# Delta inverse of a two-layer hybrid block: first transposition on VectorE, inner products of 32 columns

## Chip, cores and metric

One NeuronCore of one Trainium2 chip runs the whole program in a single launch. The metric is the device time of one execution in microseconds (us); the lower, the better. All inputs and all arithmetic of the part that the change touches are float32.

## What is computed

The reference runs two layers over 256 context tokens and 256 latent tokens of width 1024: a mixer of four parallel branches, then a dense SwiGLU (layer 0) or eight experts with the two best taken (layer 1). The change lies in one branch, the gated delta rule, which works in chunks of 64 tokens, for 4 heads and in two directions (forward, and over the flipped tokens):

```python
m = jnp.where(strict, jnp.einsum("nbhid,nbhjd->nbhij", kb, kc) * decay, 0.0)
eye = jnp.eye(C, dtype=m.dtype)
t_inv = jnp.linalg.solve(eye + m, jnp.broadcast_to(eye, m.shape))
u = t_inv @ (vc * bc[..., None])
w = t_inv @ (kb * jnp.exp(G)[..., None])
```

With C = 64, `eye + m` is a triangular 64x64 matrix with ones on its diagonal. There are 8 chunks (512 tokens) x 4 heads x 2 directions = 64 such matrices in each layer, and `t_inv` holds their inverses.

## The kernel before

**The inverse.** It is built by doubling. A matrix of 2x2 blocks has an inverse that can be read off: the entries below the diagonal change sign. From blocks of size z one gets blocks of 2z by adding, below the diagonal, -X M X, where X is the inverse so far and M the matrix. The kernel starts with the 2x2 blocks (`first_inverse`) and runs LEVELS = 5 levels, v (or q) = 0 to 4, for z = 2 to 32.

**Tiles.** `X`, `XT` (its transpose) and `M` are each 128 partitions x 4 groups x 8 x 64 columns in `arena`. A group g is a direction dr = g // 2 and one of two heads of a pair; the two halves of the partitions (`rows[0]`, `rows[1]`) hold two chunks. So one group is 128x512 elements, one direction 128x1024. `bank[0]` to `bank[7]` are the eight PSUM banks, each 128x512. `XTpairs` is another view of XT; `T1pairs` holds the masked inner products. `changing(x, v, second)` picks, of every 2z columns, the first or second z: the columns that a level changes, half of all.

**One level of one direction.** On TensorE `level_in` runs `inner_products` (L1196: 32 matmuls of 64x64 quadrants, M with XT into two banks) and `inverse_transposes` (L582: XT by the identity, 8 transposes of 128x128, which ScalarE's L1946 copies to X). VectorE's `masked_inner` (L2861) multiplies the two banks by a mask and writes T1. TensorE's `level_out` runs `outer_products` (L1206: 32 matmuls, X with the changing columns of T1, 32 columns each) and VectorE's `updated` (L2871) subtracts the result from the changing columns of XT. A float32 matmul of this kind leaves two matmul and two weight-load records in the profile, a transpose one of each.

**Ahead of the levels.** ScalarE makes the decays (L1931, L1932). GpSimd multiplies them by beta (L2242, signal `gd_Eb`) and by a mask, which makes the raw first X (L2246, signal `gd_Xp`), later the causal decays (L2249) and the scaled queries, keys and values (L2261 and on). TensorE's `token_products` (L1169, signal `gd_kk`) puts the products of keys into banks 2 and 3. VectorE takes means of another branch (L2807 to L2810, `retention_means`), then multiplies the banks by the raw X (`first_inverse`, L2834) and by the decays (`with_keys`, L2825, which gives M). TensorE's `first_transposes` multiplies X by the identity in quadrants (L1176 with `consts`), and VectorE's `first_transposed` (L2840) adds the unit matrix to what comes out and writes XT, signal `gd_XT`. `first_level` makes TensorE's inner products wait for `gd_XT`, for M and for the decays.

**What sets the order.** The order of each engine is that of the code; engines meet by semaphores alone. In each level TensorE runs level_in of direction 0, the outer products of direction 1 of the level before, the outer products of direction 0, and level_in of direction 1. VectorE runs the mask of direction 0, the update of direction 1 of the level before, the update of direction 0 and the mask of direction 1, and in level 0 the first inverse of direction 1 stands in place of the update of direction 1. After the levels follow the u and w products (L1176 with `ring`, L1271) and the scan over the chunks.

## Time and profile before

| what | value |
|---|---|
| time, median of 3 executions | 2138.18 us (2135.0 to 2138.61) |
| the profiled execution: its time | 2136.34 us |
| the profiled execution: its span | 2134.5 us |
| TensorE matmuls busy | 2067.6 us, 97% of the span, 14,758 records |
| VectorE busy | 1566.1 us, 73% |
| ScalarE busy | 1147.7 us, 54% |
| GpSimd busy | 143.4 us, 7% |
| granted clock of TensorE over the span | 0.997 |

How to read the rows below: PE is TensorE's matmuls, PEld its weight loads, DVE is VectorE, ACT is ScalarE, POOL is GpSimd, PEq and DVEq their sequencers. L1196 is line 1196 of the kernel. A timeline row has its start, its length, the engine, the line, the operation, what is written and read, and how often in a row; merged rows run from the first start to the last end. In brackets stands how long the engine was idle before it and what ended this; "issue" means that nothing the profile shows was waited for.

### The profile page before, as it was taken

How to read it: one execution, taken by the hardware profiler on the slowest of the kernel's cores; microseconds unless marked ns; L12 is line 12 of the kernel's file. 1: busy time of each engine (PE TensorE's matmuls, PEld its weight loads, DVE VectorE, ACT ScalarE, POOL GpSimd, SP SyncE). 2: the span in 40 equal slices, each digit the busy share in tenths (PEclk: the TensorE clock that was granted, in tenths of full speed). 3: DMA queues.
4: the chain of work that ended last, by engine and by line, in shares of the span. 5: the costliest groups of instructions: out<-in, count | busy, mean ns of one | idle time of the engine just before them, and what ended most of it. 6: DMA issues, size and time to landing. Idle time of an engine off the chain costs nothing. (4 is left out here: it accounts for less than half of the span.)

```text
span 2134.5 us, 35847 instructions
## 1 busy us (share of the span) xinstructions
PE 2067.6 (97%) x14758; PEld 1716.1 (80%) x14758; DVE 1566.1 (73%) x2161; ACT 1147.7 (54%) x1541; POOL 143.4 (7%) x118
## 2 busy tenths in 40 slices
PE   8999899999999999998998999999999999999997
PEld 5887787888888888877877899788888888888886
DVE  4546765889567555447566667699999999999998
ACT  4253443333432222234644345588888888888886
POOL 0013520000000000000035100100000000000000
PEclk9999999999999999999999999999999999999999
DMA  6700034454155544413000544599999999999995
GB/s 264 266 26 2 3 122 158 178 217 173 65 222 195 199 189 193 171 62 116 23 1 4 218 179 158 211 395 384 372 383 374 396 377 385 377 378 383 372 421 198
DMA packets 68485, 470.12 MB, mean 220 GB/s; under 512 B 7712, under 2 KB 8672, under 8 KB 14048
## 3 DMA queue, kind: packets, MB, share of 16 engines
q1 hardware_dynamic: 62464, 441.62, 53.5%
q10 hardware_dynamic: 4704, 21.98, 2.6%
q0 software_dynamic: 1152, 4.19, 0.5%
q8 instruction: 119, 1.95, 0.4%
q14 instruction: 46, 0.38, 0.0%
HBM read 455.15 MB, written 12.62 MB: 219 GB/s over the span
## 5 line engine op out<-in xcount | busy, mean ns | idle before, releaser
L2476 DVE TENSOR_TENSOR wsp_l<-ring,wsp_h 128x1024 fp32r<-128x1024 f32 x528 | 643.0, 1224 | 48.3 <-ACT wsp_h L1585 13.0
L1585 ACT CAST wsp_h<-ring 128x1024 fp32r<-128x1024 f32 x528 | 554.8, 1053 | 136.3 <-PE bank L729 80.7
L727 PE MATMUL bank<-wsp_h,xTs_h 128*128 128x512 f32 x704 | 278.6, 396 | 1.4 <-DVE wsp_l L2476 0.7
L729 PE MATMUL bank<-wsp_h,xTs_l 128*128 128x512 f32 x704 | 274.5, 390 | 0.0
L728 PE MATMUL bank<-wsp_l,xTs_h 128*128 128x512 f32 x704 | 274.3, 390 | 0.0
L2106 ACT CAST dsp_h<-ring 128x1024 fp32r<-128x1024 f32 x66 | 69.2, 1048 | 244.3 <-PE bank L1460 172.7
L3084 DVE TENSOR_TENSOR dsp_l<-ring,dsp_h 128x1024 fp32r<-128x1024 f32 x66 | 80.9, 1225 | 145.5 <-ACT dsp_h L2106 145.2
L1353 PE MATMUL bank<-u_hi,gsp_h 128*128 128x512 f32 (+1 forms) x512 | 174.1, 340 | 0.0
L1353 PE MATMUL bank<-u_hi,gsp_l 128*128 128x512 f32 (+1 forms) x512 | 172.1, 336 | 0.0
L1353 PE MATMUL bank<-x_lo,gsp_h 128*128 128x512 f32 (+1 forms) x512 | 172.0, 336 | 0.0
L2382 DVE SCALAR_TENSOR_TENSOR products<-ring,cond_rows 128x1024 bf16<-128x1024 f32 x128 | 156.5, 1223 | 5.0 <-DVE dsp_l L3084 0.5
L727 PEld LDWEIGHTS bank<-wsp_h,xTs_h 128*128 128x128 f32 x704 | 132.2, 188 | 29.4 <-issue 1.8
L729 PEld LDWEIGHTS bank<-wsp_h,xTs_l 128*128 128x128 f32 x704 | 132.2, 188 | 28.5
L728 PEld LDWEIGHTS bank<-wsp_l,xTs_h 128*128 128x128 f32 x704 | 132.3, 188 | 26.2
L1460 PE MATMUL bank<-x_hi,dsp_h 128*128 128x512 f32 (+1 forms) x376 | 141.3, 376 | 0.4 <-PE bank L1405 0.4
L1460 PE MATMUL bank<-x_lo,dsp_h 128*128 128x512 f32 (+1 forms) x376 | 141.2, 375 | 0.0
L1460 PE MATMUL bank<-x_hi,dsp_l 128*128 128x512 f32 (+1 forms) x376 | 141.2, 375 | 0.0
L2578 DVE TENSOR_TENSOR ring_lo<-ring,win_hi 128x1024 fp32r<-128x1024 f32 x44 | 56.3, 1279 | 100.1 <-ACT win_hi L1743 93.1
L582 PEld LDWEIGHTS bank<-consts,arena 128*128 128x128 f32 x678 | 76.2, 142 | 41.7 <-issue 22.5
L744 PE MATMUL bank<-wsp_h,hTs_h 128*128 128x512 f32 x349 | 109.3, 394 | 0.0
L744 PE MATMUL bank<-wsp_l,hTs_h 128*128 128x512 f32 x349 | 107.9, 390 | 0.0
L744 PE MATMUL bank<-wsp_h,hTs_l 128*128 128x512 f32 x349 | 107.9, 390 | 0.0
(400 smaller groups left out, 4098.4 us busy)
## 6 DMA issues: line engine op xcount, KB each, us to landing
ring<-in_moe_tiles_dram SPq DMA_DIRECT2D x264, 1024.0 KB, 7.1
ring<-in_ada_tiles_dram SPq DMA_DIRECT2D x48, 1024.0 KB, 4.8
ring<-in_ffn_tiles_dram SPq DMA_DIRECT2D x33, 1024.0 KB, 6.9
ring<-in_gate_tiles_dram SPq DMA_DIRECT2D x32, 1024.0 KB, 6.9
ring<-in_in_tiles_dram SPq DMA_DIRECT2D x22, 1024.0 KB, 4.9
arena<-in_branch_tiles_dram ACTq DMA_DIRECT2D x8, 1024.0 KB, 7.5
ring<-in_out_tiles_dram SPq DMA_DIRECT2D x8, 1024.0 KB, 4.8
x_rows<-arena SPq DMA_DIRECT2D x1, 3584.0 KB, 16.4
```

Of the source, the lines that this page charges most:

```text
L582: return pe.transpose(dst, src, ident)
L727: pe.matmul(o, xTs[0][:, kk, :], whi[:, k, :], start=(kk == 0), stop=False)
L728: pe.matmul(o, xTs[0][:, kk, :], wlo[:, k, :], start=False, stop=False)
L729: mm = pe.matmul(o, xTs[1][:, kk, :], whi[:, k, :], start=False, stop=(kk == KD - 1))
L744: mm = pe.matmul(bank[4 + hf][:, :], hTs[x][:, f, :], wsp[w][:, g % 4, 512 * hf:512 * (hf + 1)], start=(f == 0 and x == w == 0), stop=(f = ...
L1353: mm = pe.matmul(bank[b + m][:, lo:TOK], gsp[q % 3][w][:, n:n + P], x[:, k, lo:TOK], start=(k == 0 and i == 0), stop=(k == KD - 1 and i == 2))
L1460: mm = pe.matmul(bank[4 * (c % 2) + 2 * j + m][:, c0:c1], dsp[w][:, q % 3, n:n + P], x[:, c0:c1], start=(begins and k == 0 and i == 0), st ...
L1585: act.copy(wsp[0][:, g % 4, :], half_slot(MOE0, g)).then_inc(s.gq_o.up, 1)
L2106: act.copy(dsp[0][:, q % 3, :], half_slot(n, q % 2)).then_inc(g_whi.up, 1)
L2382: link(v.scalar_tensor_tensor(products[:, :], half_slot(n, b), 1.0, cond_rows[:, a, :], ALU.mult, ALU.mult, accum_out=mod_dots[:, part, 2 ...
L2476: v.tensor_tensor(wsp[1][:, g % 4, :], half_slot(MOE0, g), wsp[0][:, g % 4, :], ALU.subtract).then_inc(s.gq_pt.up, 1)
L3084: v.tensor_tensor(dsp[1][:, q % 3, :], half_slot(FFN_SLOT[q // 2], q % 2), dsp[0][:, q % 3, :], ALU.subtract).then_inc(g_wlo.up, 1)
```

## The change

The change has two parts.

1. TensorE's `first_transposes` is gone. `first_transposed(dr)` on VectorE now transposes the X of a whole direction, 128x1024, in 32x32 blocks straight into XT (the first X has entries only within 2x2 blocks on the diagonal, so transposing the 32x32 blocks where they stand is enough), waits for its own result, and adds the unit matrix to XT in place, for two groups. `with_keys` now stands ahead of `first_inverse` in both directions, and with it the wait for `gd_kk`; `first_inverse(1)` stands behind the first mask.
2. `inner_products` multiplies M by the changing columns of XT alone, 32 in place of 64, and writes them closely packed: 256 columns of each bank. `masked_inner` multiplies these 256 by the columns of the mask that belong to them (`kept`) and writes the closely packed `T1half`, which `outer_products` reads as it stands.

```diff
-        XTpairs, T1pairs = (area(at, 4 * NT, 2, CH) for at in (A_GQ + 2048, A_TR + 2048))
+        XTpairs = area(A_GQ + 2048, 4 * NT, 2, CH)
+        T1half = area(A_TR + 2048, 4 * NT, 2, CH // 2)
...
-                def first_transposes(dr):
-
-                    pe.wait_ge(*s.gd_Xv(dr + 1))
-                    for g in (2 * dr, 2 * dr + 1):
-                        block_products(4 + g, X[:, g], None).then_inc(s.gd_xt.up, 1)
-
-                def inner_products(dr):
+                def inner_products(dr, v):
 
                     for n in range(8):
                         g, u = 2 * dr + n // NT, n % NT
                         for c, k in ((0, 0), (1, 1), (0, 1), (1, 0)):
-                            mm = pe.matmul(bank[2 * dr + c][rows[k], CH * n:CH * (n + 1)], M[rows[c], g, 2 * u + k, :],
-                                           XT[rows[c], g, 2 * u + k, :], start=True, stop=True)
+                            mm = pe.matmul(bank[2 * dr + c][rows[k], CH // 2 * n:CH // 2 * (n + 1)], M[rows[c], g, 2 * u + k, :],
+                                           changing(XTpairs[rows[c], 8 * dr + n, k:k + 1, :], v, 1 - dr)[:, 0],
+                                           start=True, stop=True)
                     mm.then_inc(s.lv_mm1.up, 1)
...
-                            right = T1pairs[rows[k], 8 * dr + n, c:c + 1, :]
                             mm = pe.matmul(bank[2 * dr + k][rows[c], at], X[rows[k], g, 2 * u + c, :],
-                                           changing(right, v, 1 - dr)[:, 0], start=True, stop=True)
+                                           T1half[rows[k], 8 * dr + n, c, :], start=True, stop=True)
...
-                first_transposes(0)
                 for v in range(LEVELS):
                     level_in(0, v)
                     if v:
                         level_out(1, v - 1)
-                    else:
-                        first_transposes(1)
                     level_out(0, v)
...
                 def with_keys(g):
 
+                    v.wait_ge(*s.gd_kk(1))
                     v.wait_ge(*s.gd_Eb(g + 1))
...
-                def first_transposed(g):
-
-                    v.wait_ge(*s.gd_xt(g + 1))
-                    v.tensor_tensor(XT[:, g], bank[4 + g][:, :].rearrange("p (x n) -> p x n", n=CH), eye,
-                                    ALU.add).then_inc(s.gd_XT.up, 1)
+                def first_transposed(dr):
+
+                    def flat(x):
+
+                        return x[:, 2 * dr:2 * dr + 2].rearrange("p g x n -> p (g x n)")
+
+                    v.wait_ge(*s.gd_Xv(dr + 1))
+                    v.transpose(flat(XT), flat(X)).then_inc(s.gd_xt.up, 1)
+                    v.wait_ge(*s.gd_xt(dr + 1))
+                    for g in (2 * dr, 2 * dr + 1):
+                        v.tensor_tensor(XT[:, g], XT[:, g], eye, ALU.add).then_inc(s.gd_XT.up, 1)
...
                 retention_means()
-                first_inverse(0)
                 for g in range(2):
                     with_keys(g)
-                    first_transposed(g)
-                first_inverse(1)
+                first_inverse(0)
+                first_transposed(0)
                 def masked_inner(dr, q):
 
                     v.wait_ge(*s.lv_mm1(2 * q + dr + 1))
+                    z = 2 ** (q + 1)
+                    kept = gmask(dr, 3 + q).rearrange("p x (s h z) -> p x s h z", h=2, z=z)[:, :, :, 1 - dr, :]
                     for c in range(2):
-                        v.tensor_tensor(T1pairs[:, 8 * dr:8 * dr + 8, c, :],
-                                        bank[2 * dr + c][:, :].rearrange("p (x n) -> p x n", n=CH),
-                                        gmask(dr, 3 + q), ALU.mult).then_inc(s.lv_T1.up, 1)
+                        v.tensor_tensor(T1half[:, 8 * dr:8 * dr + 8, c, :].rearrange("p x (s z) -> p x s z", z=z),
+                                        bank[2 * dr + c][:, 0:BW].rearrange("p (x s z) -> p x s z", x=8, z=z),
+                                        kept, ALU.mult).then_inc(s.lv_T1.up, 1)
...
                         for g in (2, 3):
                             with_keys(g)
-                            first_transposed(g)
+                        first_inverse(1)
+                        first_transposed(1)
```

How this moves VectorE's instructions is seen in layer 0, from the end of `retention_means` to the first update and mask of direction 1. Before (L2834 first_inverse, L2825 with_keys, L2840 first_transposed, L2861 mask, L2871 update):

```order
L2810 TENSOR_TENSOR ring<-ring,small 128x256 x4
L2834 TENSOR_TENSOR arena<-bank,arena 128x512 x2
L2825 TENSOR_TENSOR arena<-bank,ring 128x512
L2840 TENSOR_TENSOR arena<-bank,halfc 128x512
L2825 TENSOR_TENSOR arena<-bank,ring 128x512
L2840 TENSOR_TENSOR arena<-bank,halfc 128x512
L2834 TENSOR_TENSOR arena<-bank,arena 128x512 x2
L2861 TENSOR_TENSOR arena<-bank,halfc 128x8x64 x2
L2825 TENSOR_TENSOR arena<-bank,ring 128x512
L2840 TENSOR_TENSOR arena<-bank,halfc 128x512
```

With the change (lines are those of the changed kernel: L2818 with_keys, L2827 first_inverse, L2837 the transposition, L2840 the unit matrix, L2861 mask, L2871 update):

```order
L2802 TENSOR_TENSOR ring<-ring,small 128x256 x4
L2818 TENSOR_TENSOR arena<-bank,ring 128x512 x2
L2827 TENSOR_TENSOR arena<-bank,arena 128x512 x2
L2837 STREAM_TRANSPOSE arena<-arena 128x1024
L2840 TENSOR_TENSOR arena<-arena,halfc 128x512 x2
L2861 TENSOR_TENSOR arena<-bank,halfc 128x8x32 x2
L2818 TENSOR_TENSOR arena<-bank,ring 128x512 x2
L2827 TENSOR_TENSOR arena<-bank,arena 128x512 x2
L2837 STREAM_TRANSPOSE arena<-arena 128x1024
L2840 TENSOR_TENSOR arena<-arena,halfc 128x512 x2
```

The addition of the unit matrix reads `arena` where it read a bank, and the mask of direction 0 has moved ahead of the first inverse of direction 1.

On TensorE the same place, from the key products (L1169) to those with the queries, reads before:

```order
L1169 MATMUL bank<-arena 64x64 x32
L1117 MATMUL bank<-gs,consts 128x512
L1119 MATMUL bank<-ring,consts 128x512
L1176 MATMUL bank<-consts,arena 64x64 x32
L1196 MATMUL bank<-arena 64x64 x32
L582 MATMUL bank<-consts,arena 128x128 x8
L1176 MATMUL bank<-consts,arena 64x64 x32
L1206 MATMUL bank<-arena 64x32 x32
L1196 MATMUL bank<-arena 64x64 x32
L582 MATMUL bank<-consts,arena 128x128 x8
L1169 MATMUL bank<-arena 64x64 x32
```

and with the change (L1170 key and query products, L1191 inner, L583 transposes, L1201 outer):

```order
L1170 MATMUL bank<-arena 64x64 x32
L1118 MATMUL bank<-gs,consts 128x512
L1120 MATMUL bank<-ring,consts 128x512
L1191 MATMUL bank<-arena 64x32 x32
L583 MATMUL bank<-consts,arena 128x128 x8
L1201 MATMUL bank<-arena 64x32 x32
L1191 MATMUL bank<-arena 64x32 x32
L583 MATMUL bank<-consts,arena 128x128 x8
L1170 MATMUL bank<-arena 64x64 x32
```

The two rows of 32 products with `consts` are gone, and all else stands in the order it had. In the levels behind, the number of rows and of matmuls is the same as before.

## Rows read from the trace of the kernel before

**Rows 1.** The page: busy time, share of the span and instructions of each engine.

```profile
PE 2067.6 (97%) x14758; PEld 1716.1 (80%) x14758; DVE 1566.1 (73%) x2161; ACT 1147.7 (54%) x1541; POOL 143.4 (7%) x118
```

**Rows 2.** Busy time by stretch (records): PE, PEld, DVE, ACT, POOL; clock, DMA share, GB/s.

```profile
251.50:289.90 38.40, 33.56 (x1340) 30.48 (x1342) 23.96 (x46) 13.01 (x24) 17.30 (x15) 1.00 0.02 5
...
1141.60:1180.30 38.70, 32.12 (x1299) 29.12 (x1301) 21.93 (x47) 12.22 (x24) 17.42 (x15) 1.00 0.02 4
```

**Rows 3.** Waits of layer 0, 251.5 to 290: us in total, times, longest us.

```profile
PEld bank L1196 <- issue: 4.6, 7, 1.9
...
PEld bank L1206 <- DVE arena L2861: 1.5, 4, 1.0
PE bank L1206 <- ACT arena L1946: 1.1, 2, 0.8
```

**Rows 4.** The timeline of layer 0 where level 1 ends.

```profile
262.44 0.34 PE L1196 MATMUL bank<-arena 64*64 64x64 f32 x5 [1.80 <-issue]
```

**Rows 5.** The DMA view of 251 to 291 us, 40 slices; the page's queues.

```profile
GB/s 0 16 0 0 0 16 0 0 0 16 0 0 0 16 0 0 16 0 0 0 16 0 0 16 0 0 0 16 0 0 0 16 0 0 16 0 0 0 16 0
```

```profile
q8 instruction: 119, 1.95, 0.4%
```

**Rows 6.** The timeline, layer 0: sizes that the terms are taken from.

```profile
236.53 1.22 DVE L2807 TENSOR_REDUCE small<-ring 128x16 f32<-128x1024 f32 x1
...
287.88 1.05 PEld L1206 LDWEIGHTS bank<-arena 64*64 64x64 f32 x64 [1.03 <-DVE arena L2861]
...
263.73 1.02 PEld L1196 LDWEIGHTS bank<-arena 64*64 64x64 f32 x64 [0.17 <-issue]
265.23 1.28 DVE L2861 TENSOR_TENSOR arena<-bank,halfc 128x512 f32<-128x512 f32 x2
267.05 0.75 DVE L2871 TENSOR_TENSOR arena<-arena,bank 128x256 f32<-128x256 f32 x2 [0.54 <-PE bank L1206]
```

**Rows 7.** The timeline of layer 0 ahead of the levels.

```profile
240.28 1.29 DVE L2834 TENSOR_TENSOR arena<-bank,arena 128x512 f32<-128x512 f32 x2
241.49 0.68 DVE L2825 TENSOR_TENSOR arena<-bank,ring 128x512 f32<-128x512 f32 x1
...
244.76 1.16 PE L1196 MATMUL bank<-arena 64*64 64x64 f32 x64 [1.06 <-DVE arena L2840]
...
250.76 0.68 DVE L2840 TENSOR_TENSOR arena<-bank,halfc 128x512 f32<-128x512 f32 x1
...
251.49 1.16 PE L1196 MATMUL bank<-arena 64*64 64x64 f32 x64 [0.60 <-DVE arena L2840]
```

**Rows 8.** The same place in layer 1.

```profile
1128.77 1.16 PE L1169 MATMUL bank<-arena 64*64 64x64 f32 x64
...
1130.59 1.29 DVE L2834 TENSOR_TENSOR arena<-bank,arena 128x512 f32<-128x512 f32 x2 [1.16 <-POOL arena L2246]
...
1133.22 1.05 POOL L2242 TENSOR_TENSOR ring<-ring,gs 128x512 f32<-128x512 f32 x1 [1.77 <-ACT ring L1932]
...
1135.06 1.16 PE L1196 MATMUL bank<-arena 64*64 64x64 f32 x64 [1.06 <-DVE arena L2840]
...
1141.66 1.16 PE L1196 MATMUL bank<-arena 64*64 64x64 f32 x64 [0.60 <-DVE arena L2840]
```

**Rows 9.** The timeline of VectorE, 161 to 167 us, beside GpSimd.

```profile
161.59 1.06 DVE L2430 TENSOR_TENSOR arena<-arena,consts 128x128 f32<-128x128 f32 x1
...
162.78 1.25 DVE L2432 TENSOR_TENSOR arena<-arena,consts 128x128 f32<-128x128 f32 x1
163.95 0.28 DVE L2433 TENSOR_TENSOR arena<-arena,consts 128x128 f32<-128x128 f32 x1
```

**Rows 10.** The timeline of GpSimd in layer 0, 244 to 255 us.

```profile
244.18 2.28 POOL L2246 TENSOR_TENSOR arena<-ring,halfc 128x512 f32<-128x512 f32 x2
...
246.41 4.52 POOL L2249 TENSOR_TENSOR ring<-ring,halfc 128x512 f32<-128x512 f32 x4
...
250.88 3.78 POOL L2261 TENSOR_TENSOR arena<-arena,gs 128x1024 f32<-128x1024 f32 x2
```

More of the change, by code:

```diff
@@ L84 @@
            "rt_tp": "gq_tp", "rt_T": "gq_T", "rt_yt": "gq_yt", "rt_y": "gq_y", "rt_rs": "gq_rs",
-           "u_mm": "gd_D", "u_ok": "gd_E", "qt_mm": "gd_M", "qt_ok": "gd_Eb", "gd_A": "gd_xt", "w_ok": "gd_ng", "w_mm": "gd_Xv",
+           "u_mm": "gd_D", "u_ok": "gd_E", "qt_mm": "gd_M", "qt_ok": "gd_Eb", "w_ok": "gd_ng", "w_mm": "gd_Xv",
            "rt_iv": "l2_ok"}
@@ L96 @@
     "cT_mm": 8, "cT_ok": 8, "l2_p": 4, "l2_sq": 1, "l2_rs": 1, "l2_ok": 1, "qk_mm": 4, "qk_ok": 4, "gl_mm": 1, "gl_ok": 1, "gl_e": 1,
-    "gd_ng": 2, "gd_D": 4, "gd_E": 4, "gd_Eb": 4, "gd_Em": 1, "gd_kk": 2, "gd_M": 4, "gd_Xp": 2, "gd_Xv": 2, "gd_xt": 4, "gd_XT": 4,
+    "gd_ng": 2, "gd_D": 4, "gd_E": 4, "gd_Eb": 4, "gd_Em": 1, "gd_kk": 2, "gd_M": 4, "gd_Xp": 2, "gd_Xv": 2, "gd_xt": 2, "gd_XT": 4,
     "gd_A": 4, "gd_R": 1, "gd_q": 2, "gd_k": 1, "qt_mm": 4, "qt_ok": 4,
@@ L1176, in block_products @@
                         mm = pe.matmul(bank[b][rows[c], CH * x:CH * (x + 1)], left[rows[c], x, :],
-                                       ident[rows[c], rows[c]] if right is None else right[rows[c], x, :], start=True, stop=True)
+                                       right[rows[c], x, :], start=True, stop=True)
                     return mm
@@ L1235, in level_in @@
                         first_level(dr)
-                    inner_products(dr)
+                    inner_products(dr, v)
                     inverse_transposes(2 * dr, v)
                     inverse_transposes(2 * dr + 1, v)
-                first_transposes(0)
                 for v in range(LEVELS):
```

## Prediction

> **What bounds the kernel now.** I read the page first: TensorE is busy 97% of the span [rows 1], and the other engines are waited for only in places, so what counts is how much later or earlier TensorE gets through the two inverse stages (one per layer). The view by stretches shows how small they are: from the first product with the identity to the last inner level, 241.6 to about 290 us in layer 0, and 1131.9 to 1180 us in layer 1. All the rest of the kernel is the same code before and after, and a delay in these stretches has nothing behind it that would take it up, since TensorE has hardly any idle time anywhere.
>
> Next, what the levels wait for. The waits list shows TensorE idle on "issue", which is a wait for nothing that the profile knows, several times and by up to 1.9 us [rows 3]; one such case in the timeline: in the middle of the inner products TensorE stands still for 1.80 us and goes on, on the same line, at 262.44 [rows 4]. The DMA view tells what it is. Between 251 and 291 us the only traffic is queue q8 "instruction", 11 packets (the slices of 1 us with 16 GB/s), one every 3.7 us without a break [rows 5]. Over the whole span q8 brings 119 packets and 1.95 MB, 16 KB each [rows 5], and TensorE has 2 x 14,758 records [rows 1], 248 for each packet, so q8 is TensorE's own program, some 256 instructions to a packet. The stretch 251.5 to 289.9 holds 1,340 + 1,342 TensorE records, 10.5 packets' worth, in 38.4 us: 3.66 us for 256. In layer 1 it is 1,299 + 1,301 in 38.7 us: 3.8 us for 256 [rows 2]. 64 weight loads with their 64 matmuls take only 1.02 us when nothing stops them [rows 6], so 256 instructions could pass in 2.1 us. **The levels run at the pace at which the program is fetched**, not at that of VectorE or of the products, and the fetch of one block seems to start only when the one before is used up.
>
> **The change, part by part**, by the profiled execution: 2136.3 us, which is 1.8 us under the median of the three runs (2138.18, from 2135.0 to 2138.6) and within their spread.
>
> (a) *Inner products of 32 columns instead of 64.* Outer products already move 32 columns, and 64 of their records take the time that 64 of the inner take: 1.05 and 1.02 us of weight loads [rows 6]. The number of instructions is the same. Cost and gain: nothing. The strided reading of XT moves from T1 and was paid before.
>
> (b) *masked_inner of 256 elements instead of 512.* A pair costs 1.28 us now; a pair of 256 with one operand in PSUM (L2871) costs 0.75 [rows 6]. There are 20 pairs, so VectorE has 20 x 0.53 = 10.6 us less work. In levels 1 to 4 I cost this at nothing: TensorE's next block comes when it comes, and where TensorE does wait at the last outer products of layer 0, it is for ScalarE's copy of X (L1946), which is late by itself [rows 3]. If the fetch were not there, this cover would be gone; that is the third rival.
>
> (c) *The 64x64 products with the identity go.* Each of the four calls per layer is 16 matmuls, 64 records with the weight loads, so one packet per layer. This would be worth 3.7 us per layer if the fetch were already the limit where they stand. It isn't: at 244.76 and 251.49 TensorE waits for VectorE's L2840, 1.06 and 0.60 us [rows 7]. Here too nothing is gained, and what counts is **when VectorE hands over XT**.
>
> (d) *VectorE's new order, direction 0.* VectorE is free at 240.28. Then: two with_keys 1.2, two first_inverse 1.2 (the pitch of the same operations in [rows 7]: 240.28 to 241.49 for two). The transposition of 128x1024 is in no row; its nearest is a reduction of 128x1024 with one SBUF input, 1.22 us (L2807) [rows 6], and I take that. The bound above is twice as much, 2.4 (two such passes), the bound below 0.68, which 512 elements take [rows 7]. Two waits of VectorE for itself 0.1 each, two additions 1.3. That ends at 245.4 and TensorE starts its inner products at 245.5, against 244.76: +0.7. In layer 1 VectorE now sits idle until 1130.59 for GpSimd's X (L2246); with_keys fills that gap from 1130.0, when the key products (L1169) are done, and inner starts at 1135.2 against 1135.06: +0.1 [rows 8].
>
> (e) *Direction 1.* From the start of inner(0) to that of inner(1) VectorE has, in series: inner products 1.2 (it waits for them), mask 0.65, with_keys 1.2, first_inverse 1.2, transposition 1.25, additions 1.3, and about 0.3 of signals: 7.1 us. So inner(1) starts at 252.6 and 1142.3, against 251.49 and 1141.66 [rows 7, 8]. Before, the same stretch took 6.7 and 6.6. Together with (d): **+1.1 and +0.6 us**. The update of direction 0 stands behind the additions, TensorE's level 1 behind that update, so nothing catches up; from there on the fetch paces both kernels, with blocks cut at the same places, since exactly one packet was taken out.
>
> (f) *The additions of eye now read SBUF twice, beside GpSimd.* At 161 to 164 us VectorE works on two SBUF operands beside GpSimd: 128x128 takes 0.28 us, or 1.06 and 1.25 when it has to sit out a GpSimd operation, and mostly only the first of two does. L2840 with its bank operand takes its 0.68 at 250.76 while GpSimd goes from L2249 to L2261, so an operand in PSUM spares it this [rows 7, 9, 10]. GpSimd works without a gap from 244.18 on (L2246 and L2249 1.1 us each, L2261 1.9) and from L2242 at 1133.22 on [rows 8, 10]. So each of the four pairs of additions waits between 0 and 1.2 us, and the later ones up to 1.9 if they meet L2261. Following the rows in time: pair 1 asks at 244.2, just when L2246 starts, 1.1; pair 2 asks at about 252.5 within L2261, 1.1; in layer 1 pair 1 meets the end of L2242, 0.4, pair 2 the end of L2249, 0.4. Sum 3.0, bounds 0 and 6.
>
> Sum: +1.7 from the order, +3.0 from GpSimd, 4.7 us. On the profiled execution that is 2141.0; on the median 2142.9. The four times known average 2137.0, so I set **2142.0**.
>
> The Trainium skill speaks twice here. "Runtime: NRT & Kernel Launch", section "Instruction fetch mechanics", says that instructions are refilled in blocks of 16 KiB (256 instructions) and that crossing a boundary is mostly hidden, because dispatch is slower than the fill. The trace agrees on the block (16 KB packets, one for some 250 records) and speaks against "hidden": 3.7 us per block against 2.1 of work. By that rule, (b) would count in full and the sum would be between -4 and -7; it is the third rival. "GPSIMD Engine Reference", section "Key points", says that GpSimd shares its SBUF interfaces with VectorE and contends with operations that run in a two-port mode or have two SBUF inputs. By that, the additions wait and the transposition, with one input, does not; if it does, that is the second rival.
>
> **Rivals.** *First, no meeting with GpSimd:* the additions slip into gaps. For it: an operation right behind one that waited passes at 0.28 beside a working GpSimd (L2433) [rows 9]. Against: GpSimd has no gaps once it is going. Then +1.7 stands alone: 2139.5. *Second, the transposition is dear:* it takes 2.4 us, or waits for GpSimd like the additions. Four times 1.2 on the same path: 2142 + 4.8 = 2146.8. Nothing in the trace excludes it, since no transposition is in it. *Third, faster:* VectorE paces the levels after all. For it: TensorE's outer products wait for L2861 in four places, up to 1.0 us [rows 3]. It decides from the point where TensorE's idle "issue" time before a block is not the fetch but the tail of a wait for VectorE, and then each halved mask shortens its level: 16 pairs x 0.53 = 8.5 us in levels 1 to 4 against the 1.7 to 4.7 lost ahead (where the masks of level 0 are counted already), 2138.2 - 3.8 to - 6.8, near 2133. Against it: the packets' steady 3.7 us, which doesn't change when the level's own waits do.
>
> **How the numbers follow.** Forecast (the loop keeps the pace of the fetch, XT 1 to 4 us later per layer) 0.48; first rival 0.22; second 0.20; third 0.08; something unseen 0.02. 0.2% is 4.3 us, about what a measurement can tell: above 2142.5 is slower, below 2133.9 faster. The forecast lies just under that line, so I split it nearly in half, 0.26 to 0.22; the first rival is no change, the second slower, the third faster or close to it. Same 0.26 + 0.22 + 0.02 = 0.50, slower 0.22 + 0.20 = 0.42, faster 0.08. The range: below, the first rival less the runs' own spread, 2136.5; above, the second, 2147.5.
>
> **What the profile after would show.** Right: q8 packets still one per 3.7 us through levels 1 to 4, and the distance from inner(1) of level 0 to the first u product within 0.5 us of the present one in either layer; inner(0) at about 4.5 to 6.5 us after VectorE's last L2810 in layer 0; masks at 0.41 us with VectorE more idle; additions of over 1 us beside GpSimd. Wrong: levels shorter than now by several tenths each (third rival), additions all at 0.68 (first), a transposition over 1.5 us (second).

## The result and the profile after

| | before | after |
|---|---|---|
| median | 2138.18 us (2135.0 to 2142.49, 5 executions) | 2153.99 us (2149.04 to 2156.87, 5 executions) |
| profiled execution: time, span | 2136.34, 2134.5 us | 2156.87, 2155.0 us |
| granted clock of TensorE over the span | 0.997 | 0.982 |

The ratio is 1.0064, with a 95% interval of 1.0052 to 1.0075: slower by 11 to 16 us, where the forecast was 2142.0 and the range ended at 2147.5. (The prediction gave "slower" 0.42 and "the same" 0.50.) The profiled execution is the slowest of the five; its clock is 0.982, that of the others 0.984 to 0.988. So its rows show the mechanisms a little larger than the median does.

The page after, busy time of the engines (against [rows 1]), and its queue of instructions (against [rows 5]):

```profile
span 2155.0 us, 35347 instructions
...
PE 2080.6 (97%) x14502; PEld 1728.2 (80%) x14502; DVE 1567.1 (73%) x2165; ACT 1147.9 (53%) x1541; POOL 147.3 (7%) x118
...
q8 instruction: 117, 1.92, 0.4%
```

TensorE has 256 matmul records fewer and is yet busy 13.0 us longer; VectorE has 10.6 us less in its masks and yet is not less busy (four transpositions take 5 us and the longer additions 7); GpSimd, whose code is the same, is busy 3.9 us longer. Each of the three is a lead. Two packets fewer came through q8, as said.

The view by stretches of the kernel after (columns as in [rows 2]); before, the clock was 1.00 in both inverse stages:

```profile
234.00:246.10 12.10, 7.44 (x117) 4.76 (x112) 10.90 (x15) 5.51 (x10) 8.07 (x8) 0.96 0.00 1
246.10:256.30 10.20, 5.76 (x136) 5.19 (x136) 8.10 (x10) 1.17 (x2) 10.20 (x8) 0.50 0.01 2
256.30:300.00 43.70, 39.09 (x1407) 36.05 (x1409) 20.55 (x48) 13.20 (x24) 16.43 (x14) 0.89 0.02 4
300.00:320.00 20.00, 17.97 (x341) 15.23 (x336) 9.33 (x28) 5.50 (x10) 6.35 (x3) 0.83 0.70 274
1150.00:1160.00 10.00, 5.76 (x136) 5.19 (x136) 7.88 (x10) 1.17 (x2) 10.00 (x8) 0.50 0.01 2
1160.00:1206.00 46.00, 40.10 (x1409) 37.26 (x1412) 19.79 (x51) 12.35 (x24) 15.98 (x14) 0.85 0.02 4
```

The clock column also shows 0.83 to 0.89 in the stretches behind: there it was at half again, from 306.7 to 313.5 us for example, where the scan begins.

The timeline of layer 0 shows what TensorE did before (against [rows 7, 10]):

```profile
241.24 1.28 DVE L2827 TENSOR_TENSOR arena<-bank,arena 128x512 f32<-128x512 f32 x2
242.55 1.25 DVE L2837 STREAM_TRANSPOSE arena<-arena 128x1024 f32<-128x1024 f32 x1
243.83 2.25 DVE L2840 TENSOR_TENSOR arena<-arena,halfc 128x512 f32<-128x512 f32 x2
243.94 3.16 POOL L2238 TENSOR_TENSOR arena<-ring,halfc 128x512 f32<-128x512 f32 x2
246.14 1.93 PE L1191 MATMUL bank<-arena 64*64 64x32 f32 x64 [4.70 <-DVE arena L2840]
...
248.00 1.97 PE L583 MATMUL bank<-consts,arena 128*128 128x128 f32 x8
248.14 0.75 DVE L2861 TENSOR_TENSOR arena<-bank,halfc 128x256 f32<-128x256 f32 x2 [2.05 <-PE bank L1191]
...
251.31 1.25 DVE L2837 STREAM_TRANSPOSE arena<-arena 128x1024 f32<-128x1024 f32 x1
251.52 4.21 POOL L2253 TENSOR_TENSOR arena<-arena,gs 128x1024 f32<-128x1024 f32 x2
252.59 3.67 DVE L2840 TENSOR_TENSOR arena<-arena,halfc 128x512 f32<-128x512 f32 x2
...
256.32 1.93 PE L1191 MATMUL bank<-arena 64*64 64x32 f32 x64 [3.65 <-DVE arena L2840]
```

and of layer 1 (against [rows 8]):

```profile
1142.70 1.16 PE L1170 MATMUL bank<-arena 64*64 64x64 f32 x64
...
1147.79 2.51 DVE L2840 TENSOR_TENSOR arena<-arena,halfc 128x512 f32<-128x512 f32 x2
...
1156.81 3.68 DVE L2840 TENSOR_TENSOR arena<-arena,halfc 128x512 f32<-128x512 f32 x2
...
1160.54 1.93 PE L1191 MATMUL bank<-arena 64*64 64x32 f32 x64 [3.66 <-DVE arena L2840]
```

Three things can be seen. The transposition takes 1.25 us. The pairs of additions (L2840) take 2.25, 3.67, 2.51 and 3.68 us, where two such operations alone would take 1.3: 6.9 us of waiting over the four. GpSimd's operations beside them are longer too: L2238 3.16 against 2.28 us, L2253 4.21 against 3.78 [rows 10]. And TensorE, which in the kernel before multiplied by the identity just here and idled 1.06 and 0.60 us [rows 7], now idles 4.70 and 3.65 us; behind that idle time its matmuls run at half the clock: 64 records take 1.93 us against 1.16, eight transposes 1.97 against 1.09 (L583 after, L582 before).

Direction 1's inner products start at 256.32 against 251.49, which is +4.8 us. In layer 1 they start 17.84 us behind the key products (1142.70) against 12.89 [rows 8], +5.0. Behind that the loss goes on growing. The unit-matrix matmuls that open the scan (the first row of 128x512 with `consts`) stood at 296.29 and 1186.95 us; after, they stand at 305.25 and 1207.80:

```profile
305.25 1.12 PE L609 MATMUL bank<-consts 128*128 128x512 f32 x2
...
308.43 1.22 PE L609 MATMUL bank<-consts 128*128 128x256 f32 x2
309.58 1.12 PE L1287 MATMUL bank<-S,arena 128*64 128x128 f32 x4
```

So the levels and the products behind them take 48.9 us from inner(1) on in layer 0, against 44.8 before, and 47.3 against 45.3 in layer 1. At 305.25 the profiled execution is 9.0 us behind, and the scan too begins at half the clock: four records of its first product take 1.12 us, where the same row took 0.65. When the clock is full again, at 313.5, it is 12.0 us behind. The fetch went on at its old pace where the clock was full. DMA from 256 to 296 us, 40 slices:

```profile
GB/s 0 16 0 0 0 0 16 0 0 0 16 0 0 0 16 0 0 0 0 16 0 0 16 0 0 0 16 0 0 0 16 0 0 0 16 0 0 16 0 0
```

One packet per 3 to 5 us: 10 in 40 us, against 11 in 40 before [rows 5], and the two gaps of 5 us begin at 257 and 270 us, where the clock was low (0.50 until 262, 0.87 in the mean of 270 to 280).

So there were three candidates: additions that meet GpSimd, the clock that falls while TensorE waits, and the narrowing itself.

### The profile page after: what moved, and what is told of

Same layout as the page of the kernel before. It is cut to its first block and busy times, and to the rows that moved or that the text cites. A ratio compares the mean times of both kernels' runs of the same rounds, so it can differ in the third digit from the quotient of the medians.

```text
span 2155.0 us, 35347 instructions
## 1 busy us (share of the span) xinstructions
PE 2080.6 (97%) x14502; PEld 1728.2 (80%) x14502; DVE 1567.1 (73%) x2165; ACT 1147.9 (53%) x1541; POOL 147.3 (7%) x118
## 5 line engine op out<-in xcount | busy, mean ns | idle before, releaser
L2468 DVE TENSOR_TENSOR wsp_l<-ring,wsp_h 128x1024 fp32r<-128x1024 f32 x528 | 642.7, 1223 | 48.2 <-ACT wsp_h L1577 12.6
L583 PEld LDWEIGHTS bank<-consts,arena 128*128 128x128 f32 x678 | 80.5, 148 | 40.3 <-issue 21.4
L583 PE MATMUL bank<-consts,arena 128*128 128x128 f32 x678 | 104.0, 293 | 8.1 <-DVE arena L2405 5.0
```

The costliest lines, as they stand in the source:

```text
L583: return pe.transpose(dst, src, ident)
L2468: v.tensor_tensor(wsp[1][:, g % 4, :], half_slot(MOE0, g), wsp[0][:, g % 4, :], ALU.subtract).then_inc(s.gq_pt.up, 1)
```

## The experiments

Each run was timed in five rounds beside the kernel before. Ratios are to that kernel, with their 95% intervals; 0.0001 is 0.21 us.

### The two parts apart

**e1_narrow_only** is the kernel before with part 2 alone (32 columns, packed; masks of 256). **e2_transpose_only** is part 1 alone, with inner products and masks of full width. The edits are those of the diff above, each half by itself.

> Only the second part of the change (inner products of 32 columns, masks of 256 elements, T1half), with TensorE's first transposes as before. Theory (the levels run at the pace at which TensorE's program is fetched): the number of TensorE records is that of the kernel before, so the levels don't get shorter; 0 to -2 us against the kernel before, masks at 0.41 us each, blocks of q8 still 3.7 us apart. Rival (VectorE's masks pace the levels): 16 pairs of masks in levels 1 to 4, 0.53 us each, gone from the path, -5 to -9 us.

Measured: 2140.72 us (2137.86 to 2145.73), ratio 1.0012 [1.0002, 1.0022]: slower, which neither side had expected. In its profile masks take 0.75 us a pair and VectorE has its time back, but from inner(1) to the scan the layers take 46.7 and 46.0 us, against 44.8 and 45.3 before. What is new is the clock. By stretches:

```profile
256.30:300.00 43.70, 37.32 (x1392) 33.73 (x1389) 20.23 (x50) 14.46 (x27) 17.01 (x12) 0.96 0.05 10
1141.60:1184.00 42.40, 36.00 (x1394) 32.93 (x1392) 19.53 (x50) 12.35 (x24) 21.58 (x19) 0.94 0.02 4
```

The clock is 0.96 and 0.94 where it was 1.00 [rows 2]. The narrowing gains nothing, since the fetch sets the pace, and costs about 2.6 us: the two layers' stretches have grown by 1.9 and 0.7, though inner(1) starts 0.45 us earlier in each, since the mask ahead of it is shorter. That the clock causes these 2.6 us is the reading that fits; this run alone doesn't show it.

> Only the first part (VectorE transposes the first X, new order on VectorE), with 64 columns and full masks. Theory: nearly all of the loss of the changed kernel stands here, +13 to +17 us against the kernel before (ratio 1.006 to 1.008), with the clock of TensorE halved behind the wait for XT. Rival (part of the loss comes from the narrow inner products, for example from their strided reading): +5 to +10 us. If the narrow masks gave something in the levels, this kernel is slower than the changed one by 5 us or more.

Measured: 2150.52 us (2149.42 to 2153.89), ratio 1.0061 [1.0048, 1.0074]. Nearly the whole loss is in part 1. The windows after L2840 show clock 0.50, as in the changed kernel, and the clock over the span is 0.987.

### The clock: TensorE kept at work

**e3_filled** is the changed kernel with TensorE multiplying into an unused bank while it waits for XT:

```diff
                 def first_level(dr):
+                    keep_busy(7, 5)
```

(`keep_busy(b, n)` issues n matmuls of 128x512 by the unit matrix; nobody reads the bank before it is written anew. The line stands just ahead of the wait for `gd_XT`.)

> The changed kernel, and TensorE does five unneeded products of 512 columns into bank 7 ahead of each wait for XT, so that it isn't idle there; VectorE and GpSimd work as in the changed kernel. Theory (half of the loss is the clock, which falls to 0.5 after TensorE's idle time of 4.7 us): granted clock back at 0.995 or more, inner products at 1.16 us and not 1.93, XT still late by 4.0 us in layer 0 and 4.2 in layer 1, so +7 to +10 us against the kernel before. Rival (the clock is only seen beside the loss, VectorE's lateness makes all of it): +13 us or more, as in the changed kernel.

Measured: 2150.2 us (2147.98 to 2153.28), ratio 1.0054 [1.0040, 1.0067]: some 11.5 us, between the two ranges. The inner products ran at full clock again (1.14 us), and in layer 0 the stretch from inner(1) to the scan went from 48.9 back to 44.0 us, yet in all little was won: the ratio's interval overlaps that of the change. In layer 1 the view by stretches tells why:

```profile
1150.00:1160.00 10.00, 8.05 (x327) 6.74 (x327) 6.28 (x13) 2.15 (x4) 9.92 (x10) 1.00 0.01 2
1160.00:1170.00 10.00, 7.34 (x330) 6.82 (x323) 5.77 (x15) 2.15 (x4) 4.58 (x3) 0.96 0.02 5
1170.00:1180.00 10.00, 9.91 (x216) 9.18 (x219) 1.51 (x4) 2.98 (x6) 0.00 (x0) 0.50 0.02 3
```

The clock now stood at 1.00 where it had been 0.50, and fell to 0.50 twenty microseconds later, in the middle of the levels. Filling one gap moved the loss of layer 1 to another place. The second pair of additions took 4.50 us in layer 0 and 4.49 in layer 1: it began earlier and waited longer, so that inner(1) starts as late as in the changed kernel (18.01 us behind the key products of layer 0, against 17.95).

**e10_transpose_only_filled** puts the same filling in e2, where inner products and masks are wide.

> The transposition alone, with wide inner products and masks, and TensorE kept multiplying (results unused) while it waits for X transposed; VectorE still adds the unit matrix in SBUF beside GpSimd, as in the change. Theory of two losses (late X transposed, and the clock that falls while TensorE stands idle): the filling takes the second away, so the granted clock is 0.995 or more, the additions still take 2.2 to 3.7 us and more a pair, and X transposed comes late by about 4 us in each layer: 7 to 10 us above the kernel before, a ratio of 1.0030 to 1.0048. Rival, that the clock is the whole of the transposition's loss: within 3 us of the kernel before. Rival, that the additions are the whole of it and the clock costs nothing: as the transposition alone was without filling, 1.006 (12 to 13 us).

Measured: 2144.86 us (2143.55 to 2148.85), ratio 1.0031 [1.0019, 1.0043], 6.6 us, at the lower edge of the first theory's range; both rivals fall, though the clock of the profiled execution came out at 0.993, not 0.995. The windows at 240:250, 250:260, 1140:1150 and 1150:1160 are all at 1.00. The additions are as they were or worse (the second pairs took 3.09 and 3.08 us in e2). Layer 0, and the second pair of layer 1:

```profile
244.67 2.25 DVE L2840 TENSOR_TENSOR arena<-arena,halfc 128x512 f32<-128x512 f32 x2
...
253.20 3.93 DVE L2840 TENSOR_TENSOR arena<-arena,halfc 128x512 f32<-128x512 f32 x2
...
1150.60 3.92 DVE L2840 TENSOR_TENSOR arena<-arena,halfc 128x512 f32<-128x512 f32 x2
```

e2 and e10 differ in the filling alone, and their intervals don't touch: the filling is worth some 6 us of part 1's 13. How much of that is the clock is taken up below, behind e8, since the filling also changes something else.

### The additions: an operand in PSUM

**e4_eye_bank_filled** takes away what makes the additions meet GpSimd. TensorE writes the unit matrix, repeated eight times, to bank 6, and VectorE adds it from there; TensorE is kept busy as well.

```diff
+                    if dr == 0:
+                        for c in range(2):
+                            mm = pe.matmul(bank[6][:, :].rearrange("p (x n) -> p x n", n=CH), ident,
+                                           ident[:, CH * c:CH * (c + 1)].unsqueeze(1).to_broadcast([P, 2 * NT, CH]),
+                                           start=(c == 0), stop=(c == 1))
+                        mm.then_inc(s.ey_mm.up, 1)
+                    keep_busy(7, 3 if dr == 0 else 4)
...
-                        v.tensor_tensor(XT[:, g], XT[:, g], eye, ALU.add).then_inc(s.gd_XT.up, 1)
+                        v.tensor_tensor(XT[:, g], XT[:, g], bank[6][:, :].rearrange("p (x n) -> p x n", n=CH),
+                                        ALU.add).then_inc(s.gd_XT.up, 1)
```

> The changed kernel with two edits: TensorE writes the unit matrix for a whole bank into bank 6 (two products of 512 columns) and VectorE adds it from there, so the additions have one operand in PSUM; and TensorE fills its waits with 3 and 4 unneeded products. Theory (the additions lose 7 us because both operands are in SBUF beside GpSimd): each addition takes 0.68 us, XT is late by only 1.1 and 0.6 us, clock 0.995 or more, so 0 to +3 us against the kernel before. Rival (the additions are slow for another reason, for example because they write in place behind the transposition): additions stay at 1 to 2 us and the time at +7 us or more.

Measured: 2142.78 us (2139.69 to 2148.05), ratio 1.0019 [1.0011, 1.0028]: 4 us, above the 0 to 3 of the theory and below the rival's 7. The additions took 1.28 us a pair; the clock of the profiled execution was 0.989, not 0.995, and at half from 1175.5 to 1192.5 us, in the levels.

**e5_eye_bank** is e4 without the line `keep_busy`.

> As e4 (unit matrix in bank 6, additions with one operand in PSUM), but without the filling products. TensorE is idle for about 2.4 us ahead of the first inner products and 3.4 us ahead of the second, where the changed kernel has 4.7 and 3.7. Theory (meeting GpSimd is the first cause, and the fall of the clock a consequence of the idle time that comes with it): additions at 0.68 us, +2 to +5 us against the kernel before, so most of the changed kernel's loss is gone without any filling. Rival (the removed products with the identity were what kept the clock up, whatever the additions cost): clock at 0.5 behind the first wait again and +9 us or more.

Measured: 2142.32 us (2139.51 to 2147.05), ratio 1.0019 [1.0009, 1.0028]. Its timeline, the two pairs of layer 0, with GpSimd and TensorE beside them:

```profile
243.93 1.28 DVE L2847 TENSOR_TENSOR arena<-arena,bank 128x512 f32<-128x512 f32 x2
...
245.27 1.14 PE L1191 MATMUL bank<-arena 64*64 64x32 f32 x64 [2.02 <-DVE arena L2847]
...
250.72 3.77 POOL L2259 TENSOR_TENSOR arena<-arena,gs 128x1024 f32<-128x1024 f32 x2
250.93 1.28 DVE L2847 TENSOR_TENSOR arena<-arena,bank 128x512 f32<-128x512 f32 x2
...
252.27 1.93 PE L1191 MATMUL bank<-arena 64*64 64x32 f32 x64 [2.89 <-DVE arena L2847]
```

Both pairs take 1.28 us beside a working GpSimd, and GpSimd's L2259 is back at 3.77. The same two additions with both operands in SBUF took 2.25 and 3.67. So **it is the pair of SBUF operands that waits**. The transposition, with its one operand, takes 1.25 us in every kernel here, beside GpSimd too. "GPSIMD Engine Reference" of the Trainium skill, section "Key points", lists contention for two SBUF inputs, and these rows agree. "Trainium Architecture — The Big Picture", section "What this means for kernel authors", calls the shared ports an exclusive lock, not a split of bandwidth. The rows agree here too as far as they go: single additions in e10 take from 0.69 to 2.39 us, and GpSimd is held in turn.

e5 differs from the changed kernel in this operand and in the two products that write it, and the ratio falls from 1.0064 to 1.0019: **some 9.6 us of the change's 13.7 go with it**, the waits and what they bring about. The clock is part of that. Ahead of the first inner products TensorE is now idle for 2.02 us, behind 1.88 us of writing the unit matrix, where it was idle for 4.70 in one piece, and they run at full clock (1.14 us). Behind the second wait, of 2.89 us, the clock still falls, but for a shorter time. The stretches:

```profile
240.00:250.00 10.00, 6.54 (x144) 4.08 (x142) 8.60 (x15) 2.30 (x4) 8.02 (x8) 1.00 0.01 2
250.00:260.00 10.00, 7.73 (x208) 7.19 (x208) 5.52 (x11) 1.43 (x3) 9.92 (x10) 0.66 0.01 3
```

The clock is at half for 6.8 us from 251.5 on, within that second wait, and again from 265.1; in the changed kernel it was for 17.1 us from 245.2 on. So with the products gone a wait of 2.9 us is enough for the clock to fall here, and with the long additions it falls earlier and for longer. And e4, which fills the gaps of this kernel, comes out at the same 1.0019: with narrow products the filling gained nothing that can be measured.

**e8_eye_bank_filled_wide** is e4 with the wide inner products and masks of the kernel before: the transposition without its two side effects.

> As e4, with inner products of 64 columns and masks of 128x512 as in the kernel before. Theory (32 columns keep TensorE less occupied in the levels, which costs clock and gives nothing back, as the granted clock of 0.5 at 1175 to 1192 us in e4 suggests): clock at 0.994 or more and 0 to +3 us against the kernel before, under e4's +4. Rival (narrowing is free, and e4's slow stretches come from the filling or from chance): the same as e4 within 1 us, or slower by the 0.5 us that the masks of level 0 add in each layer.

Measured: 2138.81 us (2135.41 to 2140.22), **ratio 1.0000 [0.9991, 1.0009]**. Stretches, clock 1.00 in each:

```profile
246.10:256.30 10.20, 9.38 (x258) 6.64 (x251) 8.16 (x13) 2.15 (x4) 10.12 (x10) 1.00 0.02 3
256.30:300.00 43.70, 37.34 (x1479) 33.62 (x1472) 25.88 (x52) 14.23 (x27) 16.82 (x12) 1.00 0.04 10
1141.60:1184.00 42.40, 36.89 (x1379) 31.59 (x1381) 26.86 (x54) 12.51 (x25) 20.48 (x18) 1.00 0.02 4
```

Now the versions form a ladder: e8 1.0000; with additions that meet GpSimd (e10) 1.0031, some 6 us; with TensorE left idle (e2) 1.0061, 6 us more; with the narrowing (the change) 1.0064. That last step isn't resolved: 0.6 us by the ratios, 3.5 by the medians, and the intervals overlap. Where the clock is otherwise full, the narrowing costs more clearly: e8 to e4 is 1.0000 to 1.0019, intervals [0.9991, 1.0009] and [1.0011, 1.0028], and e1 stands at 1.0012.

The ladder prices versions, not causes. Two lengths in the profiles take it apart: from a layer's key products to inner(1), which tells how late XT comes, and from inner(1) to the unit-matrix matmuls of the scan (us, layers 0 and 1):

| | key products to inner(1) | inner(1) to the scan |
|---|---|---|
| before | 12.89, 12.89 | 44.8, 45.3 |
| the change | 17.95, 17.84 | 48.9, 47.3 |
| e2 | 17.97, 17.83 | 46.3, 47.5 |
| e10 | 18.00, 17.86 | 46.4, 41.2 |
| e5 | 13.81, 13.43 | 48.2, 43.9 |
| e8 | 15.00, 15.00 | 44.5, 41.8 |

The first column doesn't depend on the clock: XT is 10.0 us late in the two layers together wherever the additions read SBUF twice, and 1.5 in e5. (In e8 the filling itself runs on past XT's arrival.) The second column shows that the filling is no clean test of the clock. In layer 0 it gained nothing (46.3 and 46.4). In layer 1, e10 and e8 are 4.1 and 3.5 us shorter than the kernel before, whose clock is 1.00 there as well and which has the same 1,521 matmul records in the stretch as e10. What they have less of is idle time on "issue": 3.8 and 3.0 us on TensorE against 7.2. The last inner products of layer 1, first before, then in e10:

```profile
1173.46 1.15 PE L1196 MATMUL bank<-arena 64*64 64x64 f32 x61
1176.15 0.33 PE L1196 MATMUL bank<-arena 64*64 64x64 f32 x3 [1.55 <-issue]
```

```profile
1185.33 0.57 PE L1190 MATMUL bank<-arena 64*64 64x64 f32 x21
1186.35 0.91 PE L1190 MATMUL bank<-arena 64*64 64x64 f32 x43 [0.44 <-issue]
```

The filling adds 80 instructions (35,427 in e10, 35,347 in e2), so blocks of 256 end at other places, and the waits for them fall elsewhere. That this makes the 4 us is the reading that fits; no run moved the block ends alone. So of the 6 us between e2 and e10 some 4 are probably not the clock. In e2 the same row is cut as before, into 61 and 3 records, so e2 and the kernel before can be compared directly: its stretches are 1.5 and 2.2 us longer. **The fallen clock cost about 4 us there**; the 6 hold the shifted blocks as well. And e8's 1.0000 is a sum too: XT 4.2 us late, and the stretches behind 3.8 us shorter.

### What paces the levels

The prediction rests on the claim that the fetch does. **e6_more_records** is the kernel before with 512 records more in levels 1 to 4, by repeating inner products of direction 0 (the results are the same):

```diff
-                    for n in range(8):
+                    for n in [0, 1, 2, 3] * (v > 0 and dr == 0) + list(range(8)):
```

> The kernel before, and in levels 1 to 4 TensorE repeats 16 of the inner products of direction 0 (same operands, same place): 64 more records in each of 8 levels, 512 in all, which is two blocks of 256; TensorE's own time for them is 8 x 0.5 us. Theory (the levels run at 3.7 us for each 256 instructions, whatever is in them): +6 to +9 us. Rival (the idle time on 'issue' is slack between engines, 1 to 1.5 us for a block, into which 0.5 us of products fit): 0 to +3 us.

Measured: 2145.25 us (2142.53 to 2147.91), ratio 1.0033 [1.0021, 1.0045]: 7.1 us for two packets, 3.5 each. The profile shows them:

```profile
q8 instruction: 121, 1.98, 0.4%
```

The "issue" waits inside the inner products stay (4.8 us at L1196's loads between 251.5 and 300 us, against 4.6 up to 290 [rows 3]), so nothing points to extra records that ran in idle time. "Runtime: NRT & Kernel Launch" of the Trainium skill, section "Instruction fetch mechanics", has block crossings mostly hidden; for these small products the measurement says they aren't.

**e7_paired_inner** goes the other way: 1,280 records fewer. One matmul with 64 rows and 128 output partitions takes the place of two of 64x64.

```diff
-                        for c, k in ((0, 0), (1, 1), (0, 1), (1, 0)):
-                            mm = pe.matmul(bank[2 * dr + c][rows[k], CH * n:CH * (n + 1)], M[rows[c], g, 2 * u + k, :],
-                                           XT[rows[c], g, 2 * u + k, :], start=True, stop=True)
+                        for c in range(2):
+                            mm = pe.matmul(bank[2 * dr + c][:, CH * n:CH * (n + 1)],
+                                           M[rows[c], g, 2 * u:2 * u + 2, :].rearrange("p k n -> p (k n)"),
+                                           changing(XTpairs[rows[c], 8 * dr + n, :, :], v, 1 - dr),
+                                           start=True, stop=True)
```

(The mask then keeps the half of each result that is meant: the pair also computes the cross products of two chunks, which are dropped.)

> The kernel before with inner products in pairs: one matmul of 64 rows x 128 columns for two chunks, which moves the 32 changing columns of both (64 columns in all), in place of two of 64x64; the blocks across are computed and never read. 16 matmuls and 64 records in place of 32 and 128, in each of 20 calls: 1,280 records less, five blocks. VectorE's masks stay at 128x512. Theory (pace of the fetch): up to 5 x 3.7 = 18 us less, until VectorE's and ScalarE's signals set the pace, so -8 to -18 us against the kernel before, and packets of q8 further apart than 3.7 us. Rival (VectorE's masks and updates pace the levels): 0 to -2 us.

Measured: 2141.0 us (2139.84 to 2144.03), ratio 1.0016 [1.0007, 1.0025], a miss of 10 us and more. TensorE in the levels:

```profile
257.43 2.00 PE L1197 MATMUL bank<-arena 64*128 64x64 f32 x32
259.36 1.09 PE L583 MATMUL bank<-consts,arena 128*128 128x128 f32 x8
260.38 2.07 PE L1208 MATMUL bank<-arena 64*64 64x32 f32 x128
262.39 2.13 PE L1197 MATMUL bank<-arena 64*128 64x64 f32 x32
```

The idle time is gone (the rows join without a gap), but 32 records of the wide form take 2.00 us, against 1.16 us for 64 narrow ones. TensorE itself had become the limit.

**e9_paired_one_direction** follows from the two: pairs in direction 0 only, so that fetch and products are nearer to each other.

> The kernel before, with the inner products of one direction in pairs (64 rows by 128 columns) and those of the other as they are: 640 records fewer. If the levels are paced by how fast TensorE's instructions arrive, 3.7 us per block of 256, a level needs about 6.9 us for its records against 8 before, while the matmuls themselves need about 7.4 us: 2 to 5 us faster. Rival, that the pairs' own duration (2.00 us for 32 of them, against 1.16 us for 64 of the narrower kind) already paces the levels: 0 to 3 us slower.

Measured: 2132.6 us (2131.36 to 2133.53), **ratio 0.9971 [0.9960, 0.9983]**, 3.6 to 8.6 us faster than the kernel before, its whole spread below the lowest execution of that kernel beside it (2134.85). Both directions are seen in its timeline:

```profile
255.97 2.00 PE L1200 MATMUL bank<-arena 64*128 64x64 f32 x32
...
260.93 1.16 PE L1205 MATMUL bank<-arena 64*64 64x64 f32 x64
...
263.05 2.00 PE L1200 MATMUL bank<-arena 64*128 64x64 f32 x32
```

From one L1200 to the next, one level, are 7.1 us. A level has 480 records here, which at 3.7 us for 256 is 6.9, and 544 in the kernel before, which is 7.9. The gain is a little above the 2 to 5 us expected. It is the one version here that is faster than both kernels.

## Why the prediction was wrong, and where it was right

*What bounds the kernel: right.* The levels go at the pace of the fetch: two packets more cost 7.1 us (e6), and fewer records gain as long as the products stay below it (e9).

*(a) and (b), narrow inner products and masks: right that nothing is gained, wrong that nothing is lost.* The pair of masks fell from 1.28 to 0.75 us, as costed, and the levels didn't shorten (e1), so the third rival is out. But e1 is 0.4 to 4.7 us slower, with clock 0.96 and 0.94 in the levels. "Cost and gain: nothing" is right for the instructions and leaves out the clock.

*(c), the products with the identity: **a step that failed**.* "Here too nothing is gained, and what counts is when VectorE hands over XT" is right about the products' own time. What it leaves out is that they were what TensorE did while VectorE worked. The signs were there: [rows 7] showed TensorE with 1.06 us of idle time because the products stood in the rest, and the step that took them away also priced its own wait at 7.1 us. I asked how late XT would be and not what TensorE would do until then.

*(d), (e), the order: right.* Sum +1.7, as +1.1 and +0.6; in e5, which has this order without the meeting, inner(1) is 0.9 and 0.5 us late. The transposition is 1.25 us against 1.22 assumed, which settles the second rival: it isn't dear and doesn't wait for GpSimd.

*(f), the additions: right mechanism, wrong size, **and the larger miss**.* Forecast were waits of 1.1, 1.1, 0.4 and 0.4 us, 3.0 in all, with a bound of 6. The four pairs measured 0.95, 2.4, 1.2 and 2.4 above their 1.3: 6.9 us, above the bound. The bound counted one wait in each pair. It rested on [rows 9], where the second of two operations slips through; here both wait when GpSimd has much queued, and the 128x1024 operations (L2253 now, L2261 then) hold VectorE longest. What the term does to XT is 8.5 us, nearly three times what I took: XT is 10.0 us late in the changed kernel and 1.5 in e5. Beside the 6.9 us, VectorE waits 0.8 us longer per layer for the first inner products at half clock (at full clock the second pair starts that much earlier and waits that much longer: 3.93 us in e10, 3.09 in e2). In time, e8 to e10 is 6.6 us and the change to e5 is 9.6, the clock's consequences included.

*The sum.* 1.7 + 3.0 = 4.7 us was forecast; the medians differ by 15.8 and the profiled executions by 20.5. The latter can be added up: 10.0 from the late XT; 4.1 and 2.0 from the stretches between inner(1) and the scan, at half clock for part of them; 3.0 at the start of layer 0's scan, at half clock from 306.7 to 313.5 us; 0.4 around 970 us and 1.5 around 1066, where the clock was at half for 13.7 and 3.4 us against 6.8 and none. These last two lie in code that the change doesn't touch, and profiles of other runs here show the same falls (13.7 us in e10, 3.4 in e8), so they are probably not the change's. That makes 21.0. The profiled execution after is 2.9 us above its median and the one before 1.8 below. The range's upper end took the dear transposition for the bad case, and nothing in it stood for the clock.

*What the profile after was to show.* Packets at the old pace: nearly (3 to 5 us apart, and longer where the clock was low). Inner(1) to the first u product within 0.5 us of before: wrong, 40.6 against 37.4 us in layer 0 and 39.6 against 37.6 in layer 1. Masks at 0.41 us: right; VectorE more idle: wrong over the span. Inner(0) 4.5 to 6.5 us after the last retention operation: right, 6.1. Additions over 1 us beside GpSimd: right, and the first rival is out with it.

What stays open: the size of the narrowing's loss on top of the transposition (0.6 us by ratio, 3.5 by medians), and the clock's exact price. The clock was never changed by itself: its price rests on pairs of kernels in which TensorE had more or less to do, and in which blocks of instructions ended at other places. No run has the wide products and the unit matrix in PSUM without filling, which would show what the missing products with the identity cost in clock alone.

## What to carry to other kernels

Before you take work off the engine that bounds the kernel, look at what it will do in that time. If it now waits for a slower chain on another engine, its clock can fall, and the price is then paid in the code behind it; compare the clock column of the stretches before you believe any sum of durations. When you fill such a gap to test this, compare stretch by stretch with the kernel before: the added instructions can shift where the waits for the fetch fall, by as much as the effect that you are after. When an operand moves from PSUM to SBUF, look for a GpSimd that is busy at that moment, follow when its queue of work ends, and count one wait for every instruction, not for the first alone. Where TensorE's instructions arrive more slowly than they execute, shorter instructions gain nothing; fewer ones do, as long as each isn't longer by more than the fetch saves.

## What was unexpected about the hardware

- The loss from the clock moves. Filling the idle time ahead of the levels kept the clock at 1.00 there, and with narrow products it fell to 0.50 at 1169 us instead (e3, ratio 1.0054); with wide products it stayed at 1.00 through layer 1 (e10, 1.0031).
- Products of half the columns, 64 records of 64x32, take 1.14 us against 1.16 for 64x64. They cost the same time, and with them the clock was 0.96 and 0.94 in the levels against 1.00 (e1).
- The same 1,521 matmul records at the same granted clock of 1.00 took 45.3 us in layer 1 before and 41.2 in e10, with less idle time on "issue" (7.2 and 3.8 us). Eighty instructions of filling, and 256 records fewer, had changed where the blocks end.
- A matmul of 64 rows by 128 output partitions takes more time than the two of 64x64 that it replaces: 32 records 2.00 us, 64 records 1.16 us. "TensorEngine Tiling (Array Packing)" of the Trainium skill, section "Tiling Modes", lists 64x128 as two tiles and 64x64 as four, which work independently; e7's rows fit that (half as many at a time), though no run took it apart.
- VectorE and GpSimd hold each other up in both directions: GpSimd's L2253 took 4.21 us beside additions from SBUF, and the same operation 3.77 beside additions with an operand in PSUM. A float32 transposition of 128x1024 in 32x32 blocks takes 1.25 us and takes no part in this.
